# A two-layer decoder trunk on eight cores: opening reordered, squares kept in a weight slot, second layer's key zeros on GpSimd, keys transposed by tile, last ticks reordered

### What is the reference?

```python
for l in range(2):
    h = rms_norm(x, mix_norm[l])                       # x: (4, 2048, 2048) float32
    q, k, v, uv, gate_logits = split(h @ w_in[l])      # 1024, 256, 256, 2048, 4096 columns
    q = apply_rope(rms_norm(q per head), cos, sin)     # 16 query heads of 64
    k = apply_rope(rms_norm(k per head), cos, sin)     # 4 key/value heads
    branch_a = sliding_window_attention(q, k, v, sinks[l]) @ w_attn_branch[l]   # window 128
    branch_b = chunked_sgu(gelu(uv), w_spatial[l], b_spatial[l], ln_g, ln_b) @ w_sgu_branch[l]
    g = sigmoid(gate_logits)
    x = x + (g[..., :2048] * branch_a + g[..., 2048:] * branch_b) @ w_out[l]
    h2 = rms_norm(x, ffn_norm[l])
    x = x + (silu(h2 @ w_gate[l]) * (h2 @ w_up[l])) @ w_down[l]
```

### What does the change do?

In the first layer's opening, `h` of tile 1 comes ahead of the key norms of tile 0, the statistics of tiles 2 and 3 go between the matmuls of key/value groups 1 and 2, and the u groups go behind group 2. Squares of tiles 0 to 2 use ten buffers in the sixth weight slot, which takes its first slab only when they are read; two waits of the weight queue are one quarter tile earlier. In the second layer's opening, two u groups go ahead of key/value group 2. Keys of a tile are transposed into one bank and copied in two operations in place of six. The second layer's key zeros are written by GpSimd. Of the u groups in the last three ticks, 6 (second layer: 2) go to the first ticks, and the rest stand before, between and after the two scores. The two `rows` matmuls after the ticks use banks 2 and 3; the first pair of the attention branch waits for `attn_end` by itself. `krot` has six buffers in place of three.

```diff
         if l == 0:
             self.early, self.middle, self.late = [(0, 0), (0, 1)], [(1, 0), (1, 1)], [(0, 2), (1, 2)]
             us = us[6:]
-            beside, drain = {}, (6, 6, 6)
+            beside, drain = {0: 2, 1: 2, 2: 2}, ((1, 1, 2), (1, 1, 2), (1, 0, 3))
         else:
-            self.early = us[:4]
+            self.early, self.middle = [(0, 0), (1, 0)], [(0, 1), (1, 1)]
             us = us[4:]
-            beside, drain = {}, (4, 4, 4)
+            beside, drain = {0: 1, 1: 1}, ((1, 1, 1), (1, 1, 1), (1, 0, 3))
...
+        self.first_sq = Ring(list(range(3, 13)))
...
-        self.krot = Ring([0, 1, 2])
+        self.krot = Ring([0, 1, 2, 3, 4, 5])
...
         for hf in range(2):
-            self.take(k("rows", hf), self.qb)
+            self.take(k("rows", hf), Ring([2 + hf]))
...
+    sqb += [wsl[NSL - 1][:, i * 384:(i + 1) * 384] for i in range(10)]
...
# tensor_program
         def kv_tr(L, t):
-            for b in L.blocks[t]:
-                name = L.k("ktr", b)
-                bank_free(name)
+            name = L.k("ktr", t)
+            bank_free(name)
+            ptb = pv(name).bitcast(BF16)
+            for i, b in enumerate(L.blocks[t]):
                 e.wait_ge(*C["krot", L.k(b)])
...
+            if br == 0 and o == 0:
+                e.wait_ge(*C["attn_end", L.l])
...
                 init_stats(0)
                 kv_group(L, 0)
                 init_stats(1)
+                kv_group(L, 1, {2 + i: (2, [2 * i, 2 * i + 1]) for i in range(8)})
                 kv_tr(L, 0)
-                kv_group(L, 1)
+                kv_group(L, 2, {4: (3, [0, 1, 2]), 9: (3, [3])})
                 us(L, L.early)
-                init_stats(2)
-                init_stats(3)
+                kv_tr(L, 1)
                 us(L, L.middle)
-                kv_group(L, 2)
+                kv_tr(L, 2)
                 us(L, L.late)
-                kv_tr(L, 1)
                 kv_group(L, 3)
...
                 kv_group(L, 1)
+                us(L, L.early)
+                kv_group(L, 2)
                 kv_tr(L, 0)
-                kv_group(L, 2)
-                us(L, L.early)
+                us(L, L.middle[:1])
                 kv_tr(L, 1)
+                us(L, L.middle[1:])
...
-                us(L, T.mid)
+                us(L, T.before)
                 if T.sc:
                     if not T.proj:
                         scores(L, T.sc, 0)
+                    us(L, T.between)
                     scores(L, T.sc, 1)
...
-                us(L, T.us)
+                us(L, T.after)
                 if i == 1:
-                    for t in list(L.blocks)[2:]:
-                        kv_tr(L, t)
+                    kv_tr(L, L.last_keys)
...
# scalar_program
                 init_squares(0)
                 init_rstd(0)
                 sinks()
+                init_squares(1, [0, 1])
                 kv_first(0)
+                init_squares(1, [2, 3])
+                init_rstd(1)
                 kv_rstd(0)
-                init_squares(1)
-                init_rstd(1)
-                kv_copy(0)
-                kv_first(1)
-                kv_rstd(1)
                 init_squares(2)
                 init_rstd(2)
-                gelus(L.early)
-                init_squares(3)
+                init_squares(3, [0, 1, 2])
+                kv_first(1)
+                kv_copy(0)
+                init_squares(3, [3])
                 init_rstd(3)
-                gelus(L.middle)
+                kv_rstd(1)
                 kv_first(2)
                 kv_rstd(2)
+                gelus(L.early)
+                kv_copy(1)
+                gelus(L.middle)
+                kv_copy(2)
                 gelus(L.late)
-                kv_copy(1)
                 kv_first(3)
                 kv_rstd(3)
...
-                gelus(T.mid)
                 if T.sc:
                     if not T.proj:
                         exps(T.sc, 0)
...
-                gelus(T.us)
+                gelus(T.before + T.between + T.after)
...
# vector_program
                 kv_sums(L, 0)
+                init_h(1)
                 kv_norms(L, 0)
-                init_h(1)
+                init_h(2)
                 kv_sums(L, 1)
                 kv_norms(L, 1)
-                init_h(2)
-                init_h(3)
                 kv_sums(L, 2)
                 kv_norms(L, 2)
+                init_h(3)
...
                 kv_sums(L, 0)
-                zero_keys(1)
                 kv_norms(L, 0)
...
# gpsimd_program
             if i == 0:
-                e.wait_ge(*C["x", 0, 2])
+                e.wait_ge(*C["x", 0, 1])
             if i == 2:
-                e.wait_ge(*C["x", 2, 3])
+                e.wait_ge(*C["x", 2, 2])
+            if i == NSL - 1:
+                e.wait_ge(*C["sqfree", (0, "mix", 2, NCH - 1)])
...
+            if i == first_keys + NSL - 1:
+                e.wait_ge(*C["ps", (0, "down", NPART - 1, *P.layers[0].downs[NPART - 1][-1])])
+                for kk in range(2):
+                    rows = slice((1 - kk) * 64, (2 - kk) * 64)
+                    e.memset(ap=kT[rows, :, :, kk, :], constant=0.0).then_inc(*C.up("pool_done", ("kzero", 1)))
```

More of the change, by code:

```diff
@@ L76 @@
     av: tuple = None
-    mid: list = field(default_factory=list)
-    us: list = field(default_factory=list)
+    before: list = field(default_factory=list)
+    between: list = field(default_factory=list)
+    after: list = field(default_factory=list)
 @dataclass
@@ L135, in __init__ @@
         self.blocks = {t: [3 * t + 1, 3 * t + 2, 3 * t + 3] for t in range(3)}
+        self.last_keys = (3, 2)[l]
         if l == 0:
@@ L153, in __init__ @@
                 T.proj = items[i]
-                T.us, us = us[:beside.get(i, 0)], us[beside.get(i, 0):]
+                T.after, us = us[:beside.get(i, 0)], us[beside.get(i, 0):]
             else:
-                T.mid, us = us[:drain[i - n]], us[drain[i - n]:]
+                a, b, c = drain[i - n]
+                T.before, T.between, T.after, us = us[:a], us[a:a + b], us[a + b:a + b + c], us[a + b + c:]
             if 0 <= i - 2 < n:
@@ L298, in init_stats @@
             for c in range(NCH if t < 3 else 4):
-                self.sq.take((*init, t, c))
+                ring = self.first_sq if t < 3 else self.sq
+                ring.take((*init, t, c))
+                self.sq.slot[(*init, t, c)], self.sq.before[(*init, t, c)] = ring.slot[(*init, t, c)], ring.before[(*init, t, c)]
         def kv_group(t, banks):
@@ L310, in kv_tr @@
         def kv_tr(t):
-            for b in L.blocks[t]:
-                self.take(k("ktr", b), self.trb)
+            self.take(k("ktr", t), self.trb)
         def us(which, ring):
@@ L321, in walk @@
             init_stats(1)
+            kv_group(1, [3, 5, 6])
+            init_stats(2)
             kv_tr(0)
-            kv_group(1, [3, 5, 6])
-            us(L.early, Ring([0, 1]))
-            init_stats(2)
+            kv_group(2, [0, 1, 2])
             init_stats(3)
-            us(L.middle, Ring([2, 0]))
-            kv_group(2, [3, 5, 6])
-            us(L.late, Ring([1, 2]))
+            us(L.early, Ring([7, 3]))
             kv_tr(1)
-            kv_group(3, [7])
+            us(L.middle, Ring([5, 6]))
+            kv_tr(2)
+            us(L.late, Ring([7, 3]))
+            kv_group(3, [2])
         else:
@@ L337, in walk @@
             kv_group(1, [3, 5, 6])
+            us(L.early, Ring([7, 4]))
+            kv_group(2, [0, 1, 2])
             kv_tr(0)
-            kv_group(2, [0, 1, 2])
-            us(L.early, Ring([7, 3, 5]))
+            us(L.middle[:1], Ring([7]))
             kv_tr(1)
+            us(L.middle[1:], Ring([3]))
         for i, T in enumerate(L.ticks):
@@ L349, in walk @@
                 self.qrot.take(k(T.proj))
-            us(T.mid, self.qb)
+            us(T.before, self.qb)
             if T.sc:
@@ L354, in walk @@
                     self.P.take(k("P", T.sc, kk))
+                    if kk == 0:
+                        us(T.between, self.qb)
             if T.av:
@@ L358, in walk @@
                 self.take(k("den", T.av), self.denb)
-            us(T.us, self.qb)
+            us(T.after, self.qb)
             if i == 1:
-                for t in list(L.blocks)[2:]:
-                    kv_tr(t)
+                kv_tr(L.last_keys)
         for hf in range(2):
-            self.take(k("rows", hf), self.qb)
+            self.take(k("rows", hf), Ring([2 + hf]))
         for T in L.steps:
@@ L493, in write_program @@
     kvn, kvt = carve(CR, 18432, 256, F32), carve(CR, 19456, 256, F32)
-    krot = [carve(CR, 20480 + 512 * i, 256, BF16) for i in range(3)]
+    krot = [carve(CR, 20480 + 512 * i, 256, BF16) for i in range(6)]
     vg = [carve(CR, 2048 * i, 512, F32) for i in range(8)]
@@ L521, in write_program @@
     h0T = carve(R[0], 8192, NCH * 128, BF16).rearrange("p (c n) -> p c n", c=NCH)
-    names = ["pe_done", "act_done", "dve_done", "cf_landed", "cs_landed", "cmb_landed", "bcl_landed",
```

(64 more changed lines are left out.)

### What does the profiler show before the change?

One profiled execution on the slowest core, in us unless ns is written; L12 is line 12 of the kernel. 1 busy time (PEld: TensorE's weight loads), 2 busy tenths in 40 slices (PEclk: granted clock), 3 DMA queues, 4 the chain that ended last, 5 costly groups with the idle time before them and its releaser, 6 DMA issues.

```text
span 3569.2 us, 48545 instructions; the slowest of 8 cores (3561.5 to 3569.2 us)
## 1 busy us (share of the span) xinstructions
PE 3466.9 (97%) x18898; PEld 1813.1 (51%) x18898; DVE 1001.6 (28%) x2041; ACT 610.9 (17%) x1094; POOL 130.2 (4%) x249
## 2 busy tenths in 40 slices
PE   6899999999999999999998899999999999999999
PEld 2355556666666666666664444444444444444444
DVE  5562443224112112112125633432241211211112
ACT  4562121112000000000012551211120000000000
POOL 0000000000000000000000000000000000000000
PEclk8999999999999999999999999999999999999999
DMA  8232434344324334334344322364543443533434
GB/s 200 48 60 36 73 70 104 71 105 101 67 50 79 68 57 75 64 69 83 60 103 115 72 50 49 68 130 78 118 88 71 78 86 61 95 67 69 83 69 126
DMA packets 50045, 287.42 MB, mean 81 GB/s; under 512 B 5536, under 2 KB 6048, under 8 KB 26656
## 3 DMA queue, kind: packets, MB, share of 16 engines
q0 software_dynamic: 35280, 235.03, 36.9%
q1 hardware_dynamic: 14544, 49.29, 4.1%
HBM read 501.48 MB, written 17.83 MB: 145 GB/s over the span
## 4 chain that ended last, share of the span: by engine, by line
PE 95%; DVE 1%; ACT 1%; issue 1%; DMA 1%; SPq 0%; DVEq 0%; ACTq 0%; POOLq 0%
PE ps L580 90%; PE ps L616 2%; PE ps L588 1%; PE ps L648 1%; PE ps L726 1%; DMA sb_bcl<-bc 0%; DVE sb_R L1035 0%; PE ps L731 0%; PE ps L704 0%; DMA sb_wsl<-wts 0%; ACT sb_R L890 0%; PE ps L737 0%; PE ps L759 0%; DVE sb_R L1066 0%; DVE sb_ss L1059 0%
## 5 line engine op out<-in xcount | busy, mean ns | idle before, releaser
L580 PE MATMUL ps<-sb_R,sb_wsl 128*128 128x384 bf16 (+1 forms) x12800 | 2379.6, 348 | 0.2 <-DVE sb_R L1035 0.2
L580 PEld LDWEIGHTS ps<-sb_R,sb_wsl 128*128 128x128 bf16 x12800 | 1252.0, 98 | 1097.2 <-issue 5.2
L580 PE MATMUL ps<-sb_CR,sb_wsl 128*128 128x384 bf16 (+1 forms) x3520 | 655.7, 347 | 0.0
L580 PEld LDWEIGHTS ps<-sb_CR,sb_wsl 128*128 128x128 bf16 x3520 | 344.5, 98 | 302.6
L1286 DVE TENSOR_TENSOR sb_CR<-ps,sb_tm 128x384 bf16<-128x384 f32 (+1 forms) x220 | 134.4, 611 | 1131.4 <-PE ps L580 1131.4
L1019 ACT ACTIVATE sb_tm<-ps 128x384 f32<-128x384 f32 (+1 forms) x220 | 117.5, 534 | 1637.5 <-PE ps L580 1632.4
L1300 DVE TENSOR_TENSOR sb_R<-ps,sb_R 128x384 f32<-128x384 f32 (+1 forms) x320 | 195.5, 611 | 442.5 <-PE ps L580 393.4
L580 PE MATMUL ps<-sb_wsl,sb_R 128*128 128x512 bf16 x1088 | 257.7, 387 | 11.6 <-DVE sb_CR L1212 8.8
L1316 POOL DMA_DIRECT2D sb_wsl<-wts x244 | 129.3, 531 | 3378.6 <-PE ps L580 2489.5
L838 ACT ACTIVATE sb_tm<-ps 128x384 f32<-128x384 f32 (+1 forms) x160 | 85.4, 534 | 603.0 <-PE ps L580 595.7
L580 PEld LDWEIGHTS ps<-sb_wsl,sb_R 128*128 128x128 bf16 x1088 | 106.7, 99 | 136.9 <-issue 22.1
(11 more groups left out here) (80 smaller groups left out, 838.8 us busy)
## 6 DMA issues: line engine op xcount, KB each, us to landing
sb_wsl<-wts POOLq DMA_DIRECT2D x180, 1024.0 KB, 9.4
sb_wsl<-wts POOLq DMA_DIRECT2D x64, 704.0 KB, 6.9
sb_R<-xt SPq DMA_DIRECT2D x12, 768.0 KB, 13.6
sb_CR<-x SPq DMA_DIRECT2D x16, 576.0 KB, 6.9
xs<-sb_R SPq DMA_DIRECT2D x16, 576.0 KB, 9.7
sb_CR<-xs SPq DMA_DIRECT2D x16, 512.0 KB, 8.6
out<-sb_R SPq DMA_DIRECT2D x32, 256.0 KB, 2.0
sb_R<-xt SPq DMA_DIRECT2D x1, 1024.0 KB, 22.0
```

The lines of the kernel that those rows point to most:

```text
L580: mm = e.matmul(out=pv(full)[:, 0:n], lhsT=lt, rhs=rh, start=(i == 0), stop=(i == len(pairs) - 1))
```

### What were the times without the change?

| | before |
|---|---|
| time, median of 3 runs | 3573.58 us |
| profiled execution | 3570.9 us, span of its slowest core 3569.2 us |
| spans of the eight cores | 3561.5 to 3569.2 us |
| TensorE matmul busy | 3466.9 us (97%) |
| VectorE, ScalarE, GpSimd busy | 1001.6, 610.9, 130.2 us |
| mean granted clock of a core | 0.987 to 0.989 of full |
| TensorE's share of the chain that ended last | 95% |

### What did the forecast say?

TensorE, busy nearly all the span, sets the end, so only its waits and the lower clock after them can be won: 48 us listed, 12 small and 13 clock make 73 us, or 3500 us, 8 in 10 between 3482 and 3530.

### Did it help?

Run time went down by 2.3%.

The changed kernel takes 3489.09 us (median of 4 runs, 3487.45 to 3554.65), the kernel before 3573.76 us; the ratio is 0.9767 (95% interval 0.9753 to 0.978), some 85 us. The profiled execution took 3490.48 us, its slowest core 3488.9 us, 80.3 us less than the span of before.

A forecast was written before the change was run, and what follows sets the result against it.

The forecast's parts named there:

- The clock give-back: Matmuls run at the lower clock after waits: 2.4 us per stretch, five or six stretches, 13 us won back, an estimate.
- The waits: TensorE's waits at four places: 53.1 us listed, 48 counted as going, plus 12 us estimated for smaller waits of the same kinds.
- Almost all of the 29 us: At both openings, key transposes wait for norms and bank copies, 13.9, 8.0 and 7.1 us; almost all expected to go.
- the fear that the prediction named: VectorE and ScalarE run in order: a norm or gelu behind the wrong wait leaves part of a gap.
- The 4.1 us for the last square tile: Statistics of the last square tile wait 4.1 us; spread over a key/value group they should not.
- The 11.2 us between the two scores: Last ticks: second score waits for the first's exponential, 11.2 us in four waits; a u group now stands between.
- The v projection: After the last tick: waits 8.8 us in two; banks now separate, but 2 us left for the reciprocal behind three gelus.
- The work moved costs the same in the first ticks.: All matmuls stay, and work moved from the last ticks was said to cost the same in the first.
- The way to a slower kernel: Opening slabs late from the sixth weight slot, GpSimd zeroing delaying the second layer's queue: two 40 us stalls, 3585 us; chance 0.03.

### Why was the prediction right, and which term was too small?

The main cause of the 85 us: TensorE waits 56.3 us less (97.5 us of waits before, 41.2 after, in the slowest cores of the profiled executions, which differ by 80.3 us), and the same 18898 matmuls take 22.9 us less busy time, since there are fewer waits behind which the granted clock falls. The prediction was 3500 us by the sum of both; 3489.1 us was measured. The range held it, the likeliest case was 11 us too slow, and the term that missed most is the clock.

**The clock give-back, said to be 13 us.** This was 2.4 us for each of five or six stretches, from two key/value groups (12.96 and 10.52 us). It measured 22.9 us in the traces. When the kernel before was only given useless matmuls in its waits, with all work in its place, it took 3552.4 us in place of 3573.8 us in the one execution that was not disturbed: 21.4 us for the clock, with the gaps as long as before. Only two stretches of before lost as much as the prediction gave to each, key/value groups of 12.96 and 12.63 us that take 10.52 us at the full clock. What its count left out were the many smaller losses behind a wait: in the last ticks 96 matmuls in 16.91 and 17.19 us that take 15.76 us, and in three of the six last ticks products of 1.06 us that take 0.6 us; behind them v projections in 5.30 us that take 3.62 us. The Trainium skill, "TensorE: Matmul & The Clock Gate", Part 1, says that the throttled clock is the default and activity releases it; by that rule the fillers had to help though they shorten no wait, and the filler kernel agrees, with a granted clock of 0.996 to 1.000 against 0.987 to 0.989.

**The waits, said to be 60 us (48 listed and 12 small).** They measured 56.3 us, so this term was right within 4 us. Of the waits that it listed 49.2 us went, against 48 us; of all others 7.1 us, against 12 us, since new waits came up.

- "Almost all of the 29 us" of the three listed rows of key transposes: all 39.7 us that the transposes of keys waited, these rows and smaller ones, are gone. But 5.3 us stand behind them (2.3 us before), at the transposes of queries, which use the same bank and wait for its copy. In the second layer's tick 2 ScalarE has the copy (1.62 us) behind a table load and a gelu (1.28 and 0.60 us), which makes 4.0 us of it. This is the fear that the prediction named, work behind the wrong wait on an engine in order.
- The 4.1 us for the last square tile: gone, and back at 4.1 us when the first opening's old order was put into the changed kernel.
- The 11.2 us between the two scores: gone from the last ticks. The 2.7 us that scores now wait for an exponential lie in the first ticks, where gelus between two exponentials cost the table loads again; and in the last ticks a new wait of 2.6 us stands ahead of the product with V, whose bank comes free later because the reciprocal runs behind gelus.
- The v projection, 8.8 us of which 2 were to stay: 0.5 us (at the pair behind it, in the first layer) and 0.7 us stay. The reason given was right, the banks. The last reciprocal does come behind three gelus, but the v projection itself (3.62 us) covers most of it. This part needed no moved group: with the last ticks of before in the changed kernel this wait stayed away.

**"The work moved costs the same in the first ticks."** It does: two u groups take 5.36 us there, at the full clock. With the last ticks of before put back into the changed kernel it took 3509.3 us, 20 us more, from both ends: four score waits (11.2 us) and two waits for query norms in the first ticks (7.7 and 6.2 us) came back.

**The way to a slower kernel**, slabs late in the opening and the zeroing holding the weight queue up: neither came. In the first layer's opening some cores wait for the first slab, 6.0 to 8.7 us on three cores of the changed kernel and 6.7 to 9.8 us on four of before, so no later. The two memsets take 4.50 us on GpSimd, and TensorE waits for no slab there. (Two stalls of 40 us on top of 3500 us would be 3580 us, where the prediction says 3585.) The one other wait for a slab (3.2 us) is at 365 us, deep in the gate pairs, and stood at 412 us before (2.7 us); behind it 16 matmuls take 6.56 us in place of 3.61 us, a loss that the prediction did not have.

What the prediction didn't ask is which part carries the gain. Half of it is not order at all: with both openings and the last ticks as before, but transposes by tile, zeros on GpSimd and separate banks kept, the kernel took 3531.2 us, 43 us less than before. Transposes by tile alone in the kernel before gave 3557.1 us, 17 us less. The orders of last ticks, first opening and second opening are worth 20, 15 and 8 us, undone one by one, and 42 us undone together. That they add says that each clears waits of its own. Separate banks for the two row matmuls and zeros on GpSimd were not run alone; the traces put them at 14 and some 5 us.

### What carries over to other kernels?

Where TensorE sets the end, price a wait at more than its length: here the clock behind it added four tenths to the waits removed (22.9 us to 56.3 us), and most of it (21.4 us) is had even by useless matmuls in the gaps, if nothing better can be moved there. Before reordering, look for waits that are only for a bank: three transposes in one bank and two matmuls in banks of their own were worth about 30 us without moving any work (17 us measured alone, 14 us read from two traces). When independent groups lie together at one end of a stage that waits at both ends, spread them, and put one between two matmuls that wait for each other's reader.

### What did the runs show of the hardware?

Matmuls of no use sped this kernel up by 0.6% (one execution): all eight cores came to a clock of 0.996 or more with fillers that cover a wait only in part (0.59 us were left of 2.74 us between the scores). The wait of 2.74 us between scores is mostly not the exponential (1.02 us): ScalarE's timeline of before has a table load ahead of it, since the gelus (L882) came in between.

```profile
249.42 0.49 ACT L882 ACTIVATE sb_R<-ps 128x384 bf16<-128x384 f32 x1 [2.11 <-PE ps L580]
249.93 1.28 ACT L890 ACT_TABLE_LOAD   x1
251.22 1.02 ACT L890 ACTIVATE sb_R<-ps 128x1024 bf16<-128x1024 f32 x1
```

The Trainium skill, "ScalarE: Activation LUTs", section "What ACT_TABLE_LOAD costs", states about 1283 ns for the load; this trace agrees, with 1.28 us. The section adds about 1380 ns of drain to every switch; that is not seen here, where the load starts as the gelu ends (249.91 us) and the exponential 1.29 us later.
